# VectorE's order in an expert block: the gated rows' low part first, then the next expert's first weight parts in two pairs

### Which function is being tuned?

```python
g_sel = top_k(m @ w_rg + b_rg, 1)              # one of 4 groups
top_v, top_i = top_k(le_g, 2)                  # two of its 4 experts
for e in range(16):
    hid = silu(t @ w_gate[e]) * (t @ w_up[e])  # 1024 -> 512
    y = y + comb[:, e:e+1] * (hid @ w_down[e]) # 512 -> 1024
```

### What does the change do?

VectorE's program in a block is put in another order; ScalarE's and TensorE's are as they were. A0 (four pieces) stood ahead of everything. Now the low part of the gated rows' first half and the product of the second half (`b_hid(n, 1)`) stand first, then two pieces of A0, then the next block's row low parts (`b_xT`) and the low part of the gated rows' second half, then the other two pieces of A0, then A1 and B as before. The second part of the diff only keeps ScalarE's list of parts what it was.

```diff
-        SPLITS = {"A0": range(KC // 2), "A1": range(KC // 2, KC), ...
+        SPLITS = {"A0": range(KC // 2), "A0a": range(KC // 4), "A0b": range(KC // 4, KC // 2), "A1": range(KC // 2, KC), ...
...
-                if splits:
-                    split(e + 1, "A0")
                 b_hidT(0, dve.snap(2 * n))
                 b_hid(n, 1)
+                if splits:
+                    split(e + 1, "A0a")
                 b_xT(dve.snap(n + 1))
                 b_hidT(1, dve.snap(2 * n + 1))
+                if splits:
+                    split(e + 1, "A0b")
                 if more:
                     split_gu(splits, e)
...
-            for part in SPLITS:
+            for part in ("A0", "A1", "B", "D0", "D1"):
                 split(0, part)
```

More of the change, by code:

```diff
@@ L281, in build @@
         STEPS = 2 * KC + DC
-        SPLITS = {"A0": range(KC // 2), "A1": range(KC // 2, KC), "B": range(KC, 2 * KC), "D0": range(2 * KC, 2 * KC + DC // 2),
+        SPLITS = {"A0": range(KC // 2), "A0a": range(KC // 4), "A0b": range(KC // 4, KC // 2), "A1": range(KC // 2, KC), "B": range(KC, 2 * KC), "D0": range(2 * KC, 2 * KC + DC // 2),
                   "D1": range(2 * KC + DC // 2, STEPS)}
```

### Where does the old version spend its time?

One profiled execution on the slowest core, in us unless ns is written; L12 is line 12 of the kernel. 1 busy time (PEld: TensorE's weight loads), 2 busy tenths in 40 slices (PEclk: granted clock), 3 DMA queues, 4 the chain that ended last, 5 costly groups with the idle time before them and its releaser, 6 DMA issues.

```text
span 1106.2 us, 17460 instructions
## 1 busy us (share of the span) xinstructions
PE 1042.5 (94%) x6217; PEld 903.7 (82%) x6218; DVE 694.9 (63%) x1122; ACT 501.4 (45%) x873; POOL 188.4 (17%) x336
## 2 busy tenths in 40 slices
PE   6999999999899999938999999998999999999896
PEld 5877799986676788838988998898899999878685
DVE  4422575731957756266699468999946763676673
ACT  6733222032211122251678357887835662654332
POOL 2611000100022213110010001001000000065441
PEclk9999999999999999958999999999999999999998
DMA  8893300222513362157599567999956744053431
GB/s 344 268 278 74 142 34 1 77 80 65 169 60 95 127 235 87 65 178 283 198 386 359 217 262 261 362 366 383 359 214 255 272 177 159 40 172 97 164 140 57
DMA packets 71704, 209.02 MB, mean 189 GB/s; under 512 B 10863, under 2 KB 36079, under 8 KB 58730
## 3 DMA queue, kind: packets, MB, share of 16 engines
q1 hardware_dynamic: 61546, 174.02, 44.2%
q0 software_dynamic: 6512, 21.77, 5.6%
q10 hardware_dynamic: 3600, 12.62, 2.8%
HBM read 169.74 MB, written 38.65 MB: 188 GB/s over the span
## 4 chain that ended last, share of the span: by engine, by line
PE 77%; DVE 12%; issue 5%; ACT 3%; DVEq 1%; DMA 1%; POOL 0%; ACTq 0%; POOLq 0%; another core or an unknown queue 0%
PE bank L612 12%; PE bank L614 12%; PE bank L613 12%; DVE w_lo L1549 4%; PE bank L604 4%; PE bank L637 4%; PE bank L639 4%; PE bank L638 4%; PE bank L708 3%; PE bank L709 3%; PE bank L710 3%; PE bank L859 2%; PE bank L861 2%; PE bank L860 2%; PE bank L598 2%
## 5 line engine op out<-in xcount | busy, mean ns | idle before, releaser
L612 PE MATMUL bank<-w_hi,xh 128*128 128x256 f32 x768 | 220.8, 287 | 1.5 <-DVE xl L1063 1.5
L613 PE MATMUL bank<-w_lo,xh 128*128 128x256 f32 x768 | 218.2, 284 | 0.0
L614 PE MATMUL bank<-w_hi,xl 128*128 128x256 f32 x768 | 218.2, 284 | 0.0
L1549 DVE SCALAR_TENSOR_TENSOR w_lo<-raw_gu,cols,w_hi 128x512 fp32r<-128x512 f32 x264 | 178.0, 746 | 9.3 <-ACT w_hi L1946 8.2
L1946 ACT ACTIVATE w_hi<-raw_gu,cols 128x512 fp32r<-128x512 f32 x264 | 165.4, 711 | 22.4 <-PE bank L614 16.4
L612 PEld LDWEIGHTS bank<-w_hi,xh 128*128 128x128 f32 x768 | 148.0, 193 | 5.0 <-DVE w_lo L1549 2.5
L613 PEld LDWEIGHTS bank<-w_lo,xh 128*128 128x128 f32 x768 | 148.3, 193 | 0.3
L614 PEld LDWEIGHTS bank<-w_hi,xl 128*128 128x128 f32 x768 | 148.1, 193 | 0.0
L612 PE MATMUL bank<-w_hi,hid_hi 128*128 128x512 f32 x192 | 79.0, 411 | 12.3 <-DVE hid_lo L1063 12.2
L2244 POOL COPY index_u<-token_u 128x1 uint32 x24 | 8.2, 342 | 400.1 <-PE bank L604 400.1
L614 PE MATMUL bank<-w_hi,hid_lo 128*128 128x512 f32 x192 | 75.2, 391 | 0.0
(11 more groups left out here) (373 smaller groups left out, 2146.6 us busy)
## 6 DMA issues: line engine op xcount, KB each, us to landing
raw_gu<-in_w_gate_up SPq DMA_DIRECT2D x64, 1024.0 KB, 5.0
raw_d<-in_w_down_rows SPq DMA_DIRECT2D x32, 1024.0 KB, 6.7
y_rows<-yb ACTq DMA_DIRECT2D x24, 512.0 KB, 6.4
raw_w<-in_w_in_blocks SPq DMA_DIRECT2D x20, 512.0 KB, 6.7
y_rows<-ones SPq DMA_DIRECT2D x16, 512.0 KB, 6.7
xr<-in_x_prompt_t SPq DMA_DIRECT2D x8, 512.0 KB, 9.2
xst<-in_x_prompt SPq DMA_DIRECT2D x8, 512.0 KB, 10.1
raw_o<-in_w_out SPq DMA_DIRECT2D x8, 512.0 KB, 3.6
```

The source lines that it names most:

```text
L612: nc.tensor.matmul(out, lh(k), rh(k), start=(k == 0), stop=False)
L613: nc.tensor.matmul(out, lh(k), rl(k), start=False, stop=False)
L614: last = nc.tensor.matmul(out, ll(k), rh(k), start=False, stop=(k == (K or len(ks)) - 1))
L1549: ins = V.scalar_tensor_tensor(out=gu_lo[:, k, :, cols_], in0=raw_gu[q // KC][:, k, :, :], scalar=gain(e, k), in1=gu_hi[:, k, :, cols_].bi ...
```

### What were the times without the change?

| what | before |
|---|---|
| time, median of 3 runs | 1111.82 us (1107.41 to 1112.4) |
| profiled execution, its span | 1107.89 us, 1106.2 us |
| PE busy (matmul) | 1042.5 us, 94% |
| DVE busy | 694.9 us, 63% |
| ACT busy | 501.4 us, 45% |
| low part of a gate/up piece, DVE L1549, x264 | 746 ns mean |
| high part of the same, ACT L1946, x264 | 711 ns mean |
| down products of two neighbouring blocks that both split weights | begin at 576.17 and 596.11 us |
| ACT's high part of the gated rows' first half in that block | 573.48 us, lasts 0.36 us |

### Did it help?

The edit hardly moved the run time (+0.43%).

| what | before | after |
|---|---|---|
| time, median of 20 runs each | 1109.72 us (1106.17 to 1113.12) | 1113.6 us (1111.08 to 1119.13) |
| profiled execution, its span | 1107.89 us, 1106.2 us | 1113.26 us, 1111.5 us |
| PE busy (matmul) | 1042.5 us | 1047.0 us |
| DVE busy | 694.9 us | 692.7 us |
| ACT busy | 501.4 us | 502.7 us |

The ratio, estimated from all 40 runs, is 1.0043, with a 95% interval of 1.0028 to 1.0057 (the two medians alone give 1.0035): a loss of 3 to 6 us.

What follows compares the result with a forecast made beforehand. TensorE was taken to bound the blocks, 18.3 us without a wait. Rows gaining about 1 us, singles losing 4 and the end 1 made about 4 us longer, half perhaps hidden by scatter: 1114.5 us, range 1106 to 1120.

Steps and rivals of the forecast that it cites:

- the wait for the low part of the gated rows' first half would go: Before the down product, TensorE's wait for VectorE's low part, 12.2 us in 9 blocks, was to be taken away.
- it would move to A1 and cost about 1 us per block: On VectorE, two A0 pieces (1.35 us) delay A1, needed before the next expert's first product: about 1 us lost.
- the work was in idle time before: In the block around 635, VectorE made A0 in idle time; A1 ended at 638.4, TensorE came at 638.7.
- a splitting block would take 19.3 us wherever it stands, perhaps 19.6 in rows: Each block that splits weights: about 18.3 + 1.0 = 19.3 us, perhaps 19.6 in a row, against 19.9 before.
- The sum: Over 15 splitting blocks: rows gain about 1 us, four singles lose 4, the last block's end another 1; about 4 longer.
- The total: Whole kernel: 1114.5 us, 1106 to 1120; chances 0.13 faster, 0.60 the same, 0.27 slower.

### Why was the prediction right?

The main cause: the change took away a wait of 12.2 us (nine blocks, before the down product) and put 12.9 us of waits in fifteen blocks in its place, all those that split the next expert's weights. The next expert's first eight weight pieces are made in two groups, A0 and then A1, four pieces each, and TensorE can't begin the next expert's block without the low parts of both. A0's second pair of low parts now stands on VectorE between the gated rows' last low part and A1. Two runs show it by its size. With the pair's work left out the waits vanish and the time goes to 0.985 of before; with four pieces there instead of two the waits grow to 32.0 us and the time to 1.032 (10 of its 33 us are a fall of TensorE's clock behind the longer waits); with the change as it is they are 12.9 us and 1.0043.

The counted waits grew by 0.7 us only, the blocks by 3.3 us in the trace. Another 1.0 us is a longer wait for the embedding weights' low part behind the last block (2.2 to 3.2 us). And a wait delays TensorE by more than the idle time counted for it: in a single splitting block the next expert's first product came 1.01 us later for 0.83 us counted. Six more waits at some 0.2 us each make about 1 us, an estimate. The remaining half a microsecond is not assigned.

- That the wait for the low part of the gated rows' first half would go: right. After the change the down product waits 0.0 us.
- That it would move to A1 and cost about 1 us per block: right. TensorE waits 0.86 us on average (12.9 / 15) for A1. A single splitting block and its successor take 1.05 us more. With the second pair alone moved, and the rest of VectorE's order as before, the same 15 waits came (12.1 us).
- That the work was in idle time before: right. In a single splitting block VectorE now idles 3.02 us and 2.10 us, then works 14 pieces in one run. During the 3.02 us, up to 632.02, it makes none of A0's pieces, though ScalarE's four high parts of A0 are made from 628.75 to 631.31: they stand behind the gated rows' low part in VectorE's program. The Trainium skill says in "PSUM — Partial Sum Buffer", section "Engine vs sequencer instructions", that the queue of VectorE is strict first in, first out; the trace agrees, as no piece of A0 passes the gated rows' low part in those 3.02 us.
- That a splitting block would take 19.3 us wherever it stands, perhaps 19.6 in rows, where ScalarE makes its high part of A0 ahead of that of the gated rows: nearly right. It takes 19.4, in rows too. The extra time for ScalarE's order showed in three blocks of the rows alone: two of 19.9 at the head of the first, where VectorE waited 1.52 us for ScalarE's high part, and one of 19.7 (1.35 us).
- The sum: four single splitting blocks cost 4.2 us (4 forecast), the two rows of four and of seven splitting blocks together gain 1.4 us (about 1), the end of the blocks loses 0.6 us (1). With 0.1 us gained in the first block that is 3.3 us in the trace (4 forecast), and 3.9 us between the medians.
- The total: 1114.5 us forecast, 1113.6 measured. That it came so near is luck. The forecast started from the median of three runs, 2.1 us above the later median of twenty, and took 1.3 us off its sum of 4 for scatter; the two nearly cancel.

Two other explanations fell. Holding back the load of A0's weights in the old order left TensorE's waits nearly as they were (10.9 us, 12.2 before) and made the blocks no longer. Giving ScalarE the same new order, so that in rows of splitting blocks VectorE need not wait for it, left all 15 waits (14.5 us).

What stays open: putting the gated rows' low part first with all of A0 right behind it shortened the blocks by 4.0 us in the trace, but its time was that of before (ratio 1.0007, 0.9986 to 1.0029). That trace's stretch ahead of the blocks was 4.9 us longer; whether this belongs to that kernel or to that execution wasn't tried. The fastest of its ten runs, 1104.96 us, is only 0.5 us under the fastest of the 23 of the kernel before (1105.43), so the gain of 4 us doesn't show in the fastest runs either.

### What carries over to other kernels?

When a piece of work is moved out of the way of one wait, ask which later result on the same engine it now stands ahead of, and whether it had been done in idle time before. Here two pieces were free in single blocks, where VectorE waited anyway, and cost 1.05 us each time they were moved into its unbroken run. Count the places where the old wait stood (9) and those where the new one will stand (15) before adding up the gain.

### What did the runs show of the hardware?

- A pause of TensorE can cost more than its length. With all four pieces of A0 moved behind the gated rows' low parts, TensorE waited 2.1 us in the middle of each of 15 blocks, and in 7 of them the granted clock then fell to 0.57 over 4 us, which puts it at the lower of the two levels, 1.2 GHz, for most of that time; it cost another 1.5 us per block. The waits of up to 1.0 us that the change itself brought left the clock at 1.00 throughout (from 510 to 960 us).
- The stretch ahead of the blocks, the same code in all kernels, ended between 501.3 and 507.4 us in the eight traces. From 475 to 505 us TensorE's granted clock is 0.50 before and 0.51 after the change, the lower level, with TensorE busy 12.0 and 11.2 of the 30 us; whether the differing length comes from that isn't shown. These 6 us are more than the whole effect of the change, so block intervals in the traces told more than totals did.
